# Hot experts after the spreading: one gather of whole used rows per key, and the second gate's weights ahead of the picks

### What is the reference?

```python
def peer_ffn(h, w_pq, peer_k1, peer_k2, peer_u, peer_v):
    q = (h @ w_pq).reshape(B, S, PEER_HEADS, 2, PEER_HALF)          # 8 heads
    s1 = einsum('bshc,kc->bshk', q[..., 0, :], peer_k1)             # 128 keys each
    s2 = einsum('bshc,kc->bshk', q[..., 1, :], peer_k2)
    v1, i1 = top_k(s1, 16); v2, i2 = top_k(s2, 16)
    vals, flat = top_k(v1[..., :, None] + v2[..., None, :], 16)
    e = i1[flat // 16] * 128 + i2[flat % 16]                        # of 16,384 experts
    g = softmax(vals)
    hid = einsum('td,tkd->tk', x, peer_u[e])                        # 128 picks of each token
    return einsum('tk,tkd->td', gelu(hid) * g, peer_v[e])           # rows of 1,024
# behind it
x = layer_norm(ALPHA * x + (1 + gate2) * y, ln2_g, ln2_b)           # gate2 = silu(c) @ w_ada[gate2] + b
```

### What was edited?

The 16 gathers of hot up halves and the 16 of hot down halves go. In their place are 16 gathers of whole rows (up and down, 8 KB), one key per slot, behind picks 85, 87, ... 115. The row list is made at pick 75 from the spread weights, and rows that no token of the core uses are out of bounds. The order around them changes with that: the spreading comes first and is copied into `hot_w` by ScalarE (`hot_shares`); it is done at four batches per pair of picks (picks 57 to 73) instead of two. Each hot tile is then turned, multiplied, put through the GELU, weighted and added within 6 picks of its gather, into PSUM banks 6 and 7. The second gate's pieces have the ring's turns behind picks 7 and 9, and their loads wait for no pick. The layer norm's two rows are made at pick 77 instead of 105, and the slots of the ring are mapped to other buffers.

```diff
-PER_SLOT = 2
-HOT_SLOTS = HOT // PER_SLOT
 RING = 15
-NORM_AT = 105
-UP, PICK, DOWN, MOD = "up", "pick", "down", "modulation"
-UP_AFTER = (7, 7, 13, 19, 23, 29, 33, 39)
-DOWN_AFTER = tuple(k | 1 for k in range(103, 103 + 2 * HOT_SLOTS, 2))
-MOD_AFTER = (59, 65, 71, 77)
-GATE_AT = MOD_AFTER[-1] + 3
+NORM_AT = 77
+PICK, HOT_ROWS, MOD = "pick", "hot rows", "modulation"
+MOD_AFTER = (7, 7, 9, 9)
+GATE_AT = MOD_AFTER[-1] + 4
+HOT_AFTER = tuple(range(85, 85 + 2 * HOT, 2))
+HIDDEN_LAG, HOT_GELU_LAG, HOT_WEIGHT_LAG, HOT_DOWN_LAG = 2, 4, 5, 6
...
-WEIGHT_LAG = 3
+HOT_ROWS_AT = 75
 COLD = float(KEYS * KEYS)
 
 
 def ring_order():
 
-    order = [(UP, n) for n, k in enumerate(UP_AFTER) if k < 0]
+    order = []
     for k in range(STEPS):
         order.append((PICK, k))
-        order += [(UP, n) for n, after in enumerate(UP_AFTER) if after == k]
-        order += [(DOWN, n) for n, after in enumerate(DOWN_AFTER) if after == k]
         order += [(MOD, n) for n, after in enumerate(MOD_AFTER) if after == k]
+        order += [(HOT_ROWS, c) for c, after in enumerate(HOT_AFTER) if after == k]
     return order
 
 
 ORDER = ring_order()
 TURN = {event: n for n, event in enumerate(ORDER)}
+FREED = {event: n + 1 for n, event in enumerate(e for e in ORDER if e[0] != HOT_ROWS)}
 
 
 def spread_after(b):
 
-    return SPREAD_FROM + 1 * b // 1
+    return SPREAD_FROM + b // 2
+
+
+def shares_done(g):
+
+    return spread_after((g + 1) * PER_GROUP - 1) + 1 | 1
+
+
+def hot_at(lag, k):
+
+    return [c for c, after in enumerate(HOT_AFTER) if after + lag == k]
 
 
 def arrived(turn):
 
-    return 16 * sum({PICK: 1, MOD: 0}.get(ORDER[n][0], PER_SLOT) for n in range(turn % RING, turn + 1, RING))
+    return 16 * sum(ORDER[n][0] != MOD for n in range(turn % RING, turn + 1, RING))
...
-        slots = [ada_slot[3], early[:, 3 * SLOT:4 * SLOT], *out_slot[0:2], spare[:, :], *in_slot[0:3], *out_slot[2:4], *in_slot[3:5], *ada_slot[0:3]]
+        slots = [ada_slot[3], early[:, 3 * SLOT:4 * SLOT], out_slot[3], *in_slot, spare[:, :], out_slot[0], *ada_slot[0:2], *out_slot[1:3], ada_slot[2]]
...
+        hot_act = mix_const[:, 0:2 * P].rearrange("p (b t) -> p b t", b=2)
...
+            def load_gate2(n):
+                slot = slots[TURN[MOD, n] % RING]
+                sp.dma_start(slot.rearrange("p (j n) -> p j n", j=PIECE_J), d["w_ada"][GATE2, n]).then_inc(gate2_in[n], 16)
+
+            load_gate2(0)
             for h in range(PEER_HEADS):
                 if h == 0:
                     sp.wait_ge(out_done, 1)
                 elif h >= 5:
                     sp.wait_ge(ada_by_dve if on_vector(SHIFT2, h - 5) else ada_by_pe, pieces_used(SHIFT2, h - 5))
                 sp.dma_start(wpq[h], d["w_pq"][h]).then_inc(wpq_in[h], 16)
-            for n in range(PIECES):
-                turn = TURN[MOD, n]
-                sp.wait_ge(slot_free, turn - RING + 1)
-                sp.dma_start(slots[turn % RING].rearrange("p (j n) -> p j n", j=PIECE_J), d["w_ada"][GATE2, n]).then_inc(gate2_in[n], 16)
+            for n in range(1, PIECES):
+                load_gate2(n)
...
-                elif turn in (2, 3, 8, 9):
+                elif turn == 2:
                     pool.wait_ge(out_done, 1)
-                elif turn == 4:
-                    pool.wait_ge(spare_clear, 1)
                 elif turn < 8:
+                    pool.wait_ge(q_done, turn - 2)
+                elif turn in (10, 11):
                     pool.wait_ge(q_done, turn - 4)
                 elif turn < RING:
-                    pool.wait_ge(q_done, turn - 6)
+                    pool.wait_ge(q_done, PEER_HEADS)
+                elif ORDER[turn - RING][0] == HOT_ROWS:
+                    pool.wait_ge(hot_free, ORDER[turn - RING][1] + 1)
                 else:
-                    pool.wait_ge(slot_free, turn - RING + 1)
+                    pool.wait_ge(slot_free, FREED[ORDER[turn - RING]])
                 return turn % RING
 
-            def gather_hot(turn, n, index):
+            def gather_hot(turn, c):
+                if c == 0:
+                    pool.wait_ge(hot_rows_ready, 1)
                 slot = slot_of(turn)
-                for c in range(PER_SLOT):
-                    pool.indirect_dma_start(slots[slot][:, c * D:(c + 1) * D], None, by_half,
-                                            bass.IndirectOffsetOnAxis(ap=index[:, n * PER_SLOT + c:n * PER_SLOT + c + 1], axis=0),
-                                            bounds_check=2 * KEYS * KEYS - 1, oob_is_err=False).then_inc(uv_in[slot], 16)
+                pool.indirect_dma_start(slots[slot], None, d["uv"], bass.IndirectOffsetOnAxis(ap=hot_u[:, c:c + 1], axis=0),
+                                        bounds_check=KEYS * KEYS - 1, oob_is_err=False).then_inc(uv_in[slot], 16)
...
-            pool.wait_ge(up_ready, 1)
-            pool.wait_ge(ada_in[PIECES - 1], 16 * (KIND_ORDER.index(SHIFT2) + 1))
-            gather_hot(TURN[UP, 0], 0, up_u)
-            gather_hot(TURN[UP, 1], 1, up_u)
             for turn, (what, n) in enumerate(ORDER):
-                if what == UP and n < 2:
-                    continue
                 if what == PICK:
                     gather_pick(turn, n)
-                elif what == UP:
-                    gather_hot(turn, n, up_u)
-                elif what == DOWN:
-                    if n == 0:
-                        pool.wait_ge(down_ready, 1)
-                    gather_hot(turn, n, down_u)
+                elif what == HOT_ROWS:
+                    gather_hot(turn, n)
...
             def late_norm_row(n):
+                act.wait_ge(spread_done, BATCHES)
                 act.wait_ge(row_done, 3 + n)
                 copy(ln2[:, n, :], bank(0, 2)).then_inc(late_row_copied, 1)
 
-            def hot_gelu(g):
-                act.wait_ge(hot_hid_done, 4 * g + 4)
-                nc.scalar.activation(hot_w[:, 4 * g:4 * g + 4, :], bank(2 + g % 2).rearrange("p (c t) -> p c t", c=4), ACT.Gelu).then_inc(hot_gelu_done, 1)
...
+            def hot_shares(g):
+                act.wait_ge(spread_done, (g + 1) * PER_GROUP)
+                copy(hot_w[:, :, g * GROUP:(g + 1) * GROUP].rearrange("p c t -> p t c"),
+                     bank(2 + g % 2)[:, 0:GROUP * HOT].rearrange("p (t c) -> p t c", t=GROUP)).then_inc(hot_shared, 1)
+
+            def hot_gelu(c):
+                act.wait_ge(hot_hid_done, c + 1)
+                if c >= 2:
+                    act.wait_ge(hot_w_ready, c - 1)
+                nc.scalar.activation(hot_act[:, c % 2, :], bank(2 + c % 2)[:, 0:P], ACT.Gelu).then_inc(hot_gelu_done, 1)
...
             def add_pair(k):
 
                 pe.wait_ge(diag_ready, k + 2)
-                behind_hot = k - 1 in DOWN_AFTER
-                if behind_hot:
-                    pe.wait_ge(first_half_added, k // 2 + DOWN_AFTER.index(k - 1) + 1)
                 for half in range(2):
-                    if behind_hot and half == 1:
-                        pe.wait_ge(slot_free, TURN[DOWN, DOWN_AFTER.index(k - 1)] + 1)
                     for c in range(2):
+                        if c == 1:
+                            for tile in hot_at(HOT_DOWN_LAG, k - 1):
+                                if half == 0:
+                                    pe.wait_ge(odd_half_added, k // 2 + tile + 1)
+                                else:
+                                    pe.wait_ge(hot_free, tile + 1)
                         slot = slots[TURN[PICK, k + c] % RING]
                         for r in range(2):
                             rows_r, home = slice(r * TILE, (r + 1) * TILE), slice((r ^ c) * TILE, ((r ^ c) + 1) * TILE)
@@ -813,43 +822,41 @@
                                       start=(k == 0), stop=(c == 0 and k == PAIRED - 2))
                         if half == 1:
                             last.then_inc(slot_free, 1)
-                        elif c == 0:
-                            last.then_inc(first_half_added, 1)
+                        elif c == 1:
+                            last.then_inc(odd_half_added, 1)
...
             def turn_rows(c):
-                turn = TURN[UP, c // PER_SLOT]
+                turn = TURN[HOT_ROWS, c]
                 pe.wait_ge(uv_in[turn % RING], arrived(turn))
                 if c == 0:
-                    pe.wait_ge(score_ready, PEER_HEADS)
+                    pe.wait_ge(late_row_copied, 2)
                 else:
                     pe.wait_ge(uT_ready, c)
-                u = slots[turn % RING][:, (c % PER_SLOT) * D:(c % PER_SLOT + 1) * D]
                 for j in range(DC):
-                    last = nc.tensor.transpose(bank(0, 2)[:, j * P:(j + 1) * P], u[:, j * P:(j + 1) * P], ident)
+                    last = nc.tensor.transpose(bank(0, 2)[:, j * P:(j + 1) * P], slots[turn % RING][:, j * P:(j + 1) * P], ident)
                 last.then_inc(u_turned, 1)
 
             def hot_hidden(c):
                 pe.wait_ge(uT_ready, c + 1)
-                if c >= 8 and c % 4 == 0:
```

(134 more changed lines are left out.)

7 lines of the change are left out of this document (1 added, 6 removed).

### What does the profiler show before the change?

The page is one execution under the profiler, slowest core; times in us unless marked ns, Lnnn a source line. Parts: engine busy times, 40 slices in busy tenths (PEclk is TensorE's granted clock), DMA queues, the critical chain, the costliest instruction groups (busy, mean ns, idle before and its releaser), DMA issues.

```text
span 538.6 us, 6994 instructions; the slowest of 8 cores (527.1 to 538.6 us)
## 1 busy us (share of the span) xinstructions
PE 420.2 (78%) x2345; PEld 232.3 (43%) x2345; DVE 360.5 (67%) x1083; ACT 172.5 (32%) x510; POOL 219.5 (41%) x195
## 2 busy tenths in 40 slices
PE   1649989979877766657786478979999979669982
PEld 0346564459754444414451134444555623213320
DVE  4752877737589795799599994858767293233375
ACT  1100271002164443623725372323323063231240
POOL 8900000111617476524636255243723287764201
PEclk9999999979989997978997879787955599988988
DMA  7999999999999999999999999999998989999951
GB/s 227 340 324 315 342 331 335 335 296 321 318 337 317 318 311 296 325 337 316 345 333 326 347 326 338 344 321 341 326 341 297 335 239 305 336 335 332 315 242 39
DMA packets 31715, 168.40 MB, mean 313 GB/s; under 512 B 8908, under 2 KB 9420, under 8 KB 13998
## 3 DMA queue, kind: packets, MB, share of 16 engines
q0 software_dynamic: 23280, 122.71, 69.0%
q1 hardware_dynamic: 7056, 45.04, 24.2%
q10 hardware_dynamic: 1344, 0.20, 0.2%
HBM read 195.73 MB, written 0.52 MB: 364 GB/s over the span
## 4 chain that ended last, share of the span: by engine, by line
PE 46%; DMA 20%; DVE 15%; issue 10%; ACT 5%; POOL 2%; another core or an unknown queue 1%; POOLq 0%; SPq 0%; DVEq 0%; ACTq 0%
PE ps L812 13%; DMA w_in_then_mix_then_wpq<-in_uv_dram,expert_u 11%; PE ps L775 6%; DMA w_ada_pieces<-in_w_ada_dram 5%; PE ps L868 5%; PE ps L886 4%; PE ps L675 4%; DMA spare<-in_uv_dram,expert_u 4%; PE ps L733 3%; DVE z L1157 2%; PE ps L638 2%; DVE w_in_then_mix_then_wpq L1192 2%; DVE w_ada_pieces L1192 2%; PE ps L897 2%; PE ps L845 1%
## 5 line engine op out<-in xcount | busy, mean ns | idle before, releaser
L812 PE MATMUL ps<-w_in_then_mix_then_wpq,diag 64*64 64x512 f32 x328 | 71.6, 807 | 33.3 <-ACT diag L447 29.5
L540 ACT ACTIVATE act_u<-hid 128x1 f32<-128x1 f32 x128 | 25.4, 198 | 165.0 <-DVE w_in_then_mix_then_wpq L1192 56.0
L423 POOL DMA_INDIRECT w_in_then_mix_then_wpq<-in_uv_dram,expert_u x44 | 51.2, 1163 | 54.7 <-PE ps L812 35.1
L423 POOL DMA_INDIRECT w_ada_pieces<-in_uv_dram,expert_u x32 | 39.8, 1244 | 66.8 <-PE ps L812 27.5
L812 PE MATMUL ps<-w_ada_pieces,diag 64*64 64x512 f32 x256 | 48.7, 687 | 17.7 <-ACT diag L447 14.1
L812 PE MATMUL ps<-w_out_then_wpq,diag 64*64 64x512 f32 x240 | 53.8, 723 | 8.9 <-issue 4.9
L423 POOL DMA_INDIRECT w_out_then_wpq<-in_uv_dram,expert_u x32 | 36.2, 1130 | 51.3 <-PE ps L812 26.4
L868 PEld LDWEIGHTS ps<-early 128*128 128x128 f32 x256 | 39.8, 243 | 19.2 <-issue 15.5
L812 PEld LDWEIGHTS ps<-w_in_then_mix_then_wpq,diag 64*64 64x64 f32 x328 | 17.5, 170 | 60.0 <-ACT diag L447 37.7
L868 PE MATMUL ps<-early 128*128 128x16 f32 x256 | 40.9, 304 | 2.0 <-DVE early L1223 2.0
L989 DVE SCALAR_TENSOR_TENSOR early<-w_ada_pieces,c_act,early 128x1024 f32<-128x1024 f32 x29 | 38.4, 1324 | 5.2 <-DMA w_ada_pieces<-in_w_ada_dram 4.3
(11 more groups left out here) (263 smaller groups left out, 843.2 us busy)
## 6 DMA issues: line engine op xcount, KB each, us to landing
w_ada_pieces<-in_w_ada_dram SPq DMA_DIRECT2D x22, 1024.0 KB, 11.7
w_in_then_mix_then_wpq<-in_w_pq_dram SPq DMA_DIRECT2D x5, 1024.0 KB, 18.3
w_out_then_wpq<-in_w_out_dram SPq DMA_DIRECT2D x2, 2048.0 KB, 31.9
w_in_then_mix_then_wpq<-in_w_qkv_dram SPq DMA_DIRECT2D x4, 768.0 KB, 17.5
w_ada_pieces<-in_w_pq_dram SPq DMA_DIRECT2D x3, 1024.0 KB
w_in_then_mix_then_wpq<-in_w_pin_dram SPq DMA_DIRECT2D x1, 2048.0 KB, 26.3
early<-in_xT_dram SPq DMA_DIRECT2D x1, 1024.0 KB, 13.3
w_out_then_wpq<-in_w_ada_dram SPq DMA_DIRECT2D x1, 1024.0 KB, 11.3
```

The source lines that it names most:

```text
L423: pool.indirect_dma_start(slots[slot], None, d["uv"], bass.IndirectOffsetOnAxis(ap=expert_u[:, k:k + 1], axis=0), bounds_check=KEYS * KEYS ...
L540: nc.scalar.activation(act_u[:, k:k + 1], hid[:, k:k + 1], ACT.Gelu).then_inc(gelu_done, 1)
L812: last = mm(bank(4 + 2 * c + half)[home, :], tile_diag[rows_r, (k + c) % 8, :], slot[rows_r, D + half * NB:D + (half + 1) * NB], start=(k ...
```

### How fast was the old version?

| what | measured |
| --- | --- |
| median of 3 runs | 539.11 us |
| the profiled execution | 540.44 us |
| its span, the slowest core (core 4) | 538.6 us |
| spans of the 8 cores | 527.1 to 538.6 us |
| PE / VectorE / ScalarE / GpSimd busy | 420.2 / 360.5 / 172.5 / 219.5 us |
| moved by the transfer engines | 168.40 MB, mean 313 GB/s |
| packets, all, and those under 8 KB | 31,715 and 13,998 |
| mean granted TensorE clock of the core | 0.888 |

### What happened to the run time?

The kernel now needs 3.1% more time.

| | before | after |
| --- | --- | --- |
| median of 4 runs | 538.87 us | 556.67 us |
| ratio, with its 95% interval | | 1.031 (1.026 to 1.036) |
| the profiled execution, and its span | 540.44, 538.6 us | 559.26, 557.5 us |
| mean span of the 8 cores | 533.1 us | 552.1 us |
| gather queue, mean of the 8 cores | 121.71 MB | 119.90 MB |

What follows compares the result with a forecast made beforehand. Transfers were taken to bound the kernel around the change, with TensorE second. From 539 us, less 14 for bytes saved and 4 for the dip, plus 8 for stall and early VectorE work, it forecast 529 us, range 518 to 550.

Steps and rivals of the forecast that it cites:

- 14 us of bytes saved: Gather queue: about 4 of 8.4 MB of hot up rows come back, 4.4 MB saved, 13 to 14 us.
- 4 us of a closed dip: Where the spreading ends: transfer engines only 0.84 busy; closing that dip may save 4 us more.
- 8 us of stall and early VectorE work: Added time: 6 us of transfer stall during the spreading, 2 us of early VectorE work, nearly full there.
- the right price of a pair of picks with its four batches: Spreading: such a pair asks 5.7 to 10.7 us of TensorE where its transfers need about 5.
- the 40 us that the ring was to hide: Spreading, eight pairs: TensorE falls 6 to 45 us behind; the 15 slots hide some 40, leaving 6 us stall.
- only move: Second gate's pieces: their loads only change place; no time was put on this.
- the stage of hot pairs even: Pairs with hot rows: 6.5 us of TensorE against 6.6 of transfers, even while the clock stays high.
- the way to slower that the prediction named: Hot pairs: clock near 0.8, 8 us for each of 16, end about 552 us; slower by over 1%: chance 0.20.

### Why was the prediction wrong?

It forecast 529 us (518 to 550), from 14 us of bytes saved and 4 us of a closed dip less 8 us of stall and early VectorE work. The kernel took 556.67 us.

**Main cause: the stall of the transfers while TensorE spreads the hot weights was sized at 6 us and is 27.** The mean share of busy transfer engines in 320 to 400 us, over eight cores, went from 0.99 to 0.65: 80 x 0.34 = 27 us. With half of the spreading matmuls left out the share came back to 0.91 and the kernel took 0.981 of the kernel before, where the whole change takes 1.031; with nothing but the four batches per pair put into the kernel before, that lost 1.8%. The prediction had the mechanism, and the right price of a pair of picks with its four batches (5.7 to 10.7 us; 10.6 at the low clock). It let TensorE fall 6 to 45 us behind the transfers, took 40 of that as hidden by the ring of 15 slots, and kept 6.

- **The step that failed is the 40 us that the ring was to hide.** On core 1 the eight turns and the pair ahead of them took 75 us (304.1 to 378.9 us in the chain), for nine pairs of picks whose transfers need about 5 us each, 45 in all. TensorE fell 30 us behind, inside the predicted 6 to 45, and a ring that hides 40 would have left no stall. The transfers of that core stood still for 33 us of 320 to 400 us (a share of 0.59). The ring was not empty when the spreading began: between 240 and 320 us VectorE of core 1 waited 8.1 us for gathers to land before the change, as the first rows below say (who waited for whom: total us, times, longest), and not at all after it. So landed picks lay in the slots already: VectorE was the limit there (27.95 of 30 us busy from 230 to 260 us), and by 330 us, 20 us after the first spread, the share was down to 0.66. This cause is read from the traces; no run varied the ring's fill.

```profile
DVE w_out_then_wpq L1192 <- DMA w_out_then_wpq<-in_uv_dram,expert_u: 3.2, 2, 2.1
DVE w_in_then_mix_then_wpq L1192 <- DMA w_in_then_mix_then_wpq<-in_uv_dram,expert_u: 2.4, 3, 1.6
DVE early L1192 <- DMA early<-in_uv_dram,expert_u: 1.7, 1, 1.7
DVE w_ada_pieces L1192 <- DMA w_ada_pieces<-in_uv_dram,expert_u: 0.8, 1, 0.8
```

The kernel after on core 1, by stretch (VectorE's busy time is the third, the share the last but one):

```profile
230.00:260.00 30.00, 16.05 (x108) 4.32 (x100) 27.95 (x129) 13.10 (x42) 12.77 (x12) 0.77 0.98 334
320.00:330.00 10.00, 10.00 (x51) 7.14 (x51) 4.83 (x9) 2.56 (x7) 2.06 (x2) 0.55 0.66 235
```

- The clock. TensorE was 30.00 of 30 us busy from 350 to 380 us at a granted clock of 0.50, its level of 1.2 GHz, and the turns of the chain took 7.2 to 10.6 us each. With 16 dense matmuls added among the spreading ones the mean clock of 320 to 400 us was 0.89 in place of 0.64, and the transfers' idle time to 500 us 30.1 us in place of 40.1; the kernel's time, 1.026 (1.012 to 1.040) of the kernel before, does not show that gain clearly.
- The second gate's pieces. The prediction had them "only move". They moved out of the stretch where the transfers now stand still: 4.2 MB, by estimate 13 us at 330 GB/s. What it would be worth to leave them there no run has measured.

**The bytes saved are 1.8 MB and not 4.4.** The prediction took a little under half of the hot rows as used, from packet counts. The gather queue fell by 1.82 MB on average; at 4 KB for each unused row that is 443 of 2,048 rows, so 78% are used. With rows 0 to 99 of each 128 loaded, also 78%, the queue moved the same 119.9 MB. At 330 GB/s the saving is 5.5 us in place of 14.

**A new wait was not seen, 8 us.** The prediction had the stage of hot pairs even, 6.5 us of TensorE against 6.6 of transfers, with no wait between them. Behind pick 85 a hot tile keeps its slot for six picks, and the in-order gathers stop behind it. With a hold of four picks the share of 400 to 500 us rose from 0.94 to 0.99 and the kernel took 554.16 us in place of 562.34, the mean of its cores 4.6 us less.

**The dip did not close** as 4 us of gain. It was read on core 4, with a share of 0.84; over eight cores the kernel before had 0.96 in 400 to 440 us, which is 1.6 us to gain, and the kernel after has 0.95. What was a dip at the spreading's end became the hole.

**Right:** a hot pair costs TensorE 6.5 us. It took 1.88 + 1.98 + 0.87 + 1.72 = 6.45 us in the chain, at a clock of 0.94 to 1.00. So the way to slower that the prediction named, hot pairs at a clock near 0.8 that end at 552 us, came near the time by luck and not by its mechanism: that stage had its clock.

The sum of the means over eight cores: the transfers' idle time grew by 27 us in 320 to 400 us and 4 us in 400 to 500, shrank by 2 us ahead of it and by 5 us behind 500 us, and their busy time fell by 5 us: 19 us, as the mean span did (533.1 to 552.1). The 5 us at the end were not looked into.

### What carries over to other kernels?

A transfer that needs a list can only be saved if the list is made in time: ask first which engine must finish what before the first gather of that list has its turn, and at what clock. Do not count all slots of a ring as what hides a burst, but only those still in flight when it begins: here, by the traces, there were few. Look at whether the consumer waits for landings just ahead of it. In a ring filled by one in-order queue, each slot counts with the time it is held, so a tile that is held for six picks shortens the ring for all.

### What did the hardware show?

- TensorE's granted clock fell to 0.50 while it was busy without a gap (30.00 of 30 us), in a stretch of 128x128 weight loads with 16 columns moved each and pairs of picks. Sixteen matmuls of 128x512 among them, some 14 us of work, raised the mean clock of 320 to 400 us from 0.64 to 0.89 and shortened the stage from 69 to 59 us. The Trainium skill ("TensorE: Matmul & The Clock Gate", Part 1) has the gate release when TensorE has been busy and close after idle time. The stretch from 350 to 380 us differs, a full engine at the low level, and the measurement decides: what the engine was busy with mattered here.
- A stretch can have a lower clock once work is taken out of it. Without the hot tiles TensorE was busy for 40.0 of the 80 us from 200 to 280 us instead of 59.5, as means over eight cores, and its mean clock there was 0.73 instead of 0.89.
